# The second block's exits: the sum into the residual on GpSimd instead of VectorE

## The edit

In the five exits that have a next sublayer, VectorE no longer does `added`. It signals each product of a tile with the root (`y_part`; the last tile signals the bank's release, as before). GpSimd waits for that signal, adds the tile into the residual, and signals `y_sum`, for which VectorE's `scaled` of the tile already waited. In GpSimd's program the eight sums stand behind the splits of the four weight blocks that the next sublayer begins with. The last exit is as it was.

```diff
--- before.py
+++ after.py
@@ -1376,7 +1376,7 @@
     "vectors_in", "vectors_turned", "modulation", "h_split", "square", "square_taken", "y_scaled", "y_square",
     "y_cross", "mean_ready", "root_ready", "root_spread", "tanh", "hidden", "m_in", "gate_out0",
     "gate_out1", "gate_in0", "gate_in1", "y_sum", "dve_step", "tables", "pre_std", "post_ready", "scaled", "new_mean",
-    "h_high", "y_added", "out_turned", "out_written")
+    "h_high", "y_added", "y_part", "out_turned", "out_written")
 MIXER_SIGNALS = dict(
     params_in=192, dt_spread=1, tanh_r=1, tanh_x=1, sines=2, r_ready=1, x_ready=1, angle_ready=1, c_rows=64,
     c_turned=2, b_powers=2, b_turned=8, c_powers=2, k_taps=2, m_cleared=1, u_out=16, u_in=128, injected=4, states=4,
@@ -1394,7 +1394,7 @@
         self.s = {x: self.sem(x) for x in SECOND_SIGNALS}
         self.s.update(mixer)
         self.since = {x: n * layer for x, n in MIXER_SIGNALS.items()}
-        self.bank_used = None
+        self.bank_used, self.y_ready, self.y = None, None, None
 
 
 def second_block(nc, block, mem, consts, own, prev, after, carried, out, bank, xT, xh, xl, l, mod_b, norm_pre,
@@ -1574,6 +1574,8 @@
         for label, b in (("sq2", 7), ("ysq2", 6), ("ycr2", 5), ("post2", 4), ("pre3", 7)):
             hold(label, b)
     own.bank_used = used
+    own.y_ready = [(evac[turn[f"post{i}"][0]], turn[f"post{i}"][1] + 1) for i in range(NSUB)]
+    own.y = y
 
     staged = [0, 0, 0, 0, 0, 1, 0, 1, 0, 1, 0, 1]
 
@@ -1775,14 +1777,29 @@
                 for b in range(4):
                     split_lo(nc, pool, ring, i * 4 + (first + b), b, BLK)
 
-        quads(4, B_G + 4)
+        def residual(of, i):
+
+            for k in range(KT):
+                if k < KT - 1:
+                    pool.wait_ge(of.s["y_part"], 7 * i + k + 1)
+                else:
+                    pool.wait_ge(*of.y_ready[i])
+                nc.gpsimd.tensor_tensor(xT[:, k, :], xT[:, k, :], of.y[:, k, :], ALU.add).then_inc(of.s["y_sum"], 1)
+
+        if prev is not None:
+            residual(prev, 2)
+        quads(4, B_U + 4)
+        residual(own, 0)
+        quads(B_U + 4, B_G + 4)
         for b in range(2):
             split_lo(nc, pool, ring, B_G + 4 + b, b, BLK)
         pool.wait_ge(s["b_turned"], since["b_turned"] + 8)
         nc.gpsimd.memset(Mt[:, :, :].rearrange("p g c -> p (g c)"), 0.0).then_inc(s["m_cleared"], 1)
         for b in range(2, 4):
             split_lo(nc, pool, ring, B_G + 4 + b, b, BLK)
-        quads(B_G + 8, B_END)
+        quads(B_G + 8, B_IN[1] + 4)
+        residual(own, 1)
+        quads(B_IN[1] + 4, B_END)
 
     @block.tensor
     def _(pe):
@@ -2451,6 +2468,8 @@
                 ins = V.tensor_tensor(y[:, k, :], y[:, k, :], held(label), MUL)
                 if k == KT - 1:
                     read(ins, label)
+                elif i < EXITS:
+                    ins.then_inc(s["y_part"], 1)
                 else:
                     step.mark(ins)
                     at[k] = step.n
@@ -2478,13 +2497,11 @@
                     added(k)
                 dve.wait_ge(s["y_sum"], 8 * i + KT)
                 return
-            added(0)
             dve.wait_ge(s["root_spread"], 2 * i + 3 - E0)
             scaled(0)
             for k in range(KT):
                 if k + 1 < KT:
                     part(k + 1)
-                    added(k + 1)
                     scaled(k + 1)
                 low(i + 1, k)
             to, to_i = stage(i + 1)
```

## The program it belongs to

```python
def pre(x_in, i):
    return rms_norm(x_in, norm_pre[l, i]) * (1.0 + mod[:, i, 1]) + mod[:, i, 0]

def post_add(x_in, y, i, res_w):
    return x_in + res_w * mod[:, i, 2] * rms_norm(y, norm_post[l, i])

x = post_add(x, swiglu(pre(x, 0), ffn_w_in[l, 0], ffn_w_out[l, 0]), 0, FFN_RES)
y = token_mixer(pre(x, 1), ...)
x = post_add(x, y, 1, 1.0)
x = post_add(x, swiglu(pre(x, 2), ffn_w_in[l, 1], ffn_w_out[l, 1]), 2, FFN_RES)
```

## The kernel as it stood

| | |
|---|---|
| median of 3 runs | 3380.43 us (3380.31 to 3387.36) |
| profiled execution, its own time | 3376.51 us |
| its span | 3374.6 us |
| TensorE (PE) busy | 3227.2 us, 96% |
| TensorE weight load (PEld) busy | 2543.4 us, 75% |
| VectorE (DVE) busy | 2096.6 us, 62% |
| ScalarE (ACT) busy | 1182.3 us, 35% |
| GpSimd (POOL) busy | 1334.4 us, 40% |
| chain that ended last | PE 57%; DVE 7%; DMA 2%; POOL 1% |

### Profiler output for the unedited kernel

One profiled execution on the slowest core, in us unless ns is written; L12 is line 12 of the kernel. 1 busy time (PEld: TensorE's weight loads), 2 busy tenths in 40 slices (PEclk: granted clock), 3 DMA queues, 4 the chain that ended last, 5 costly groups with the idle time before them and its releaser, 6 DMA issues.

```text
span 3374.6 us, 43762 instructions
## 1 busy us (share of the span) xinstructions
PE 3227.2 (96%) x16074; PEld 2543.4 (75%) x16074; DVE 2096.6 (62%) x2758; ACT 1182.3 (35%) x1808; POOL 1334.4 (40%) x565
## 2 busy tenths in 40 slices
PE   8999999999996999989998999999998999989998
PEld 6666787666785888878677888878887876878887
DVE  3877785877785444899378543464459974784422
ACT  3354423354423222433343222432233334332233
POOL 3302343312341445634143444634464431634454
PEclk8999999999997999999999999999998999999999
DMA  4524482534472332476333332333335771423322
GB/s 131 163 85 122 131 248 79 158 91 122 131 225 59 108 99 81 98 114 99 67 94 94 100 93 83 103 93 93 92 87 90 120 111 32 134 82 95 96 83 75
DMA packets 577891, 359.50 MB, mean 107 GB/s; under 512 B 48898, under 2 KB 528588, under 8 KB 577484
## 3 DMA queue, kind: packets, MB, share of 16 engines
q1 hardware_dynamic: 573908, 351.02, 40.4%
q10 hardware_dynamic: 3832, 6.42, 0.5%
HBM read 344.53 MB, written 10.49 MB: 105 GB/s over the span
## 4 chain that ended last, share of the span: by engine, by line
PE 57%; DVE 7%; DMA 2%; SPq 1%; ACT 1%; POOL 1%; issue 1%; ACTq 0%; POOLq 0%; DVEq 0%
PE bank L158 18%; PE bank L159 17%; PE bank L160 17%; DMA w_raw<-in_mix_w_in_dram 2%; SPq L1724 1%; POOL w_lo L152 1%; DVE xT L2463 1%; PE bank L2029 1%; PE bank L2008 1%; DVE w_s L2348 1%; PE bank L2041 0%; PE bank L1988 0%; DVE z_s L2348 0%; DVE y_s L2451 0%; DVE th_s L2470 0%
## 5 line engine op out<-in xcount | busy, mean ns | idle before, releaser
L152 POOL TENSOR_TENSOR w_lo<-w_raw,w_hi 128x1024 fp32r<-128x1024 f32 (+2 forms) x552 | 1326.5, 2409 | 2004.6 <-ACT w_hi L144 1998.9
L158 PE MATMUL bank<-xh,w_lo 128*128 128x512 f32 x2432 | 973.5, 400 | 46.7 <-DVE xl L2428 27.7
L159 PE MATMUL bank<-xl,w_hi 128*128 128x512 f32 x2432 | 956.5, 393 | 0.0
L160 PE MATMUL bank<-xh,w_hi 128*128 128x512 f32 x2432 | 956.0, 393 | 0.0
L144 ACT ACTIVATE w_hi<-w_raw 128x1024 fp32r<-128x1024 f32 (+2 forms) x552 | 565.8, 1027 | 785.3 <-PE bank L160 674.1
L158 PEld LDWEIGHTS bank<-xh,w_lo 128*128 128x128 f32 x2432 | 462.6, 190 | 164.5 <-issue 48.7
L159 PEld LDWEIGHTS bank<-xl,w_hi 128*128 128x128 f32 x2432 | 463.0, 190 | 98.1 <-issue 4.3
L160 PEld LDWEIGHTS bank<-xh,w_hi 128*128 128x128 f32 x2432 | 462.3, 190 | 98.1
L158 PE MATMUL bank<-HH_s,w_lo 128*128 128x512 f32 x704 | 274.2, 389 | 0.0
L160 PE MATMUL bank<-HH_s,w_hi 128*128 128x512 f32 x704 | 273.9, 389 | 0.0
L159 PE MATMUL bank<-HL_s,w_hi 128*128 128x512 f32 x704 | 273.9, 389 | 0.0
(11 more groups left out here) (509 smaller groups left out, 4393.8 us busy)
## 6 DMA issues: line engine op xcount, KB each, us to landing
w_raw<-in_ffn_w_in_dram SPq DMA_DIRECT2D x176, 512.0 KB, 3.8
m_raw_l<-in_mod_w_dram SPq DMA_DIRECT2D x128, 512.0 KB, 4.9
w_raw<-in_w_in_dram SPq DMA_DIRECT2D x80, 512.0 KB, 4.0
w_raw<-in_mix_w_in_dram SPq DMA_DIRECT2D x64, 512.0 KB, 10.1
w_raw<-in_ffn_w_out_dram SPq DMA_DIRECT2D x64, 384.0 KB, 3.4
w_raw<-in_ffn_w_out_dram SPq DMA_DIRECT2D x64, 320.0 KB, 3.2
m_half_l<-in_mod_w_dram SPq DMA_DIRECT2D x32, 256.0 KB, 2.7
w_raw<-in_w_out_dram SPq DMA_DIRECT2D x16, 512.0 KB, 4.9
```

The costliest lines, as they stand in the source:

```text
L152: nc.gpsimd.tensor_tensor(ring.lo[s][:, 0:width], ring.raw[s][:, 0:width], ring.hi[s][:, 0:width].bitcast(F32), ALU.subtract).then_inc(rin ...
L158: nc.tensor.matmul(out, wl, xh, start=start, stop=False)
L159: nc.tensor.matmul(out, wh, xl, start=False, stop=False)
L160: return nc.tensor.matmul(out, wh, xh, start=False, stop=stop)
```

## Measured

The edit cost 0.7% of the run time.

The changed kernel takes 3404.72 us (median of 6 runs, 3398.96 to 3410.51), beside 3381.06 us for the kernel before (6 runs): 1.007 times as long, 95% interval 1.0053 to 1.0086, so 23.7 us more. The profiled executions have spans of 3374.6 us before and 3405.2 us after; 5.8 of those 30.6 us were there at the start of the first changed exit, ahead of which the change does nothing.

The account below looks back on a forecast made before the run. It took VectorE's tile, about 3.6 us, to set the exits' pace, no longer hidden by TensorE. Head (0.75 + 0.83) and rate (+4) gave about 5.5 us an exit, 27 in five, less 1: 3406 us, between 3396 and 3419.

Parts of the forecast that it names:

- VectorE's order: In each tile of an exit, VectorE's scaling stands right behind the same tile's product and would wait for GpSimd's sum between.
- The sum takes about 1.3 us on GpSimd: GpSimd's sum of one tile, taken as 1.3 us, between half of its 128x1024 time (1.18) and its 128x512 mean (1.45).
- Two handovers of 0.13 us each, 3.6 us a tile: Per tile, sum plus two VectorE-GpSimd handovers: 1.55 us for 0.72, so VectorE's tile goes from 2.77 to about 3.6 us.
- The head comes 1.6 us later: Start of an exit: first sum, behind GpSimd's split, ends 0.75 us later; the second sum adds 0.83 us.
- The slower pace of the tiles costs 4 us an exit: Eight tiles of an exit, from first low part to TensorE's end: 27.3 us instead of about 23.3, so +4.
- 5.5 us an exit, 27 us in five: Head and slower tile rate together: about 5.5 us for each changed exit, 27 us over the five.
- Later waits swallow about 1 us: Waits on transfers may absorb some of the exits' delay; 1 us taken off the total for it.

## Review

### Why the prediction was right, and what its terms were worth

The forecast was 3406 us, slower; 3404.72 us came. The main cause is the one that was named: VectorE's order. The scaling of a tile stands right behind the product of the same tile, so while GpSimd makes the sum between them VectorE has nothing to do. GpSimd's sum takes 1.28 us and VectorE stands 1.39 us for it, instead of working 0.69 us. A tile took 3.40 us instead of 2.77, more than the 2.72 us of TensorE's products for it. With the sum left on GpSimd and VectorE's product moved one tile ahead, a tile took 2.51 us and the kernel 3378.06 us beside 3383.42 us before the change: the cost vanished from the total by a change of order alone. At the exits it fell from 18.1 to 4.1 us in the traces.

Point by point:

- *The sum takes about 1.3 us on GpSimd.* It took 1.278 us on the mean of 40. The page "GPSIMD Engine Reference" of the Trainium skill, section 3.1, puts an elementwise fp32 sum with N=2048 on GpSimd at 1.96 times VectorE's time; for the 512 columns here it was 1.28 against 0.69 us, 1.85 times, which comes near.
- *Two handovers of 0.13 us each, 3.6 us a tile.* Too much: GpSimd started 0.08 us after the product's end (1455.83 to 1455.91) and VectorE 0.03 us after the sum's (1457.19 to 1457.22). A tile took 3.40 us.
- *The head comes 1.6 us later* (0.75 for the first sum behind GpSimd's split, 0.83 for the second). From the start of the first product with the root to the end of the first low part it was 8.00 us instead of 6.73: 1.3 us.
- *The slower pace of the tiles costs 4 us an exit.* It cost 2.3. VectorE finished its eight tiles 29.32 us after the first product instead of 24.21, 5.1 us late. TensorE ended its products of these tiles at 34.42 to 34.44 us in each of the five exits, instead of 30.43 to 31.08 (mean 30.81): 3.6 us with the head. Two errors. With the handovers too dear, the forecast put the last low part 22.5 us after the first, where it came 21.3 after it (and the products behind it took 5.1 us, not 4.8). And the time of these products before the change was taken as 23.3 us from the first low part, where it was 23.7 in this exit and 24.1 on the mean of five: TensorE stands 4.7 to 5.5 us before them and begins them at the lower clock, and how long it stays there varies (granted clock 0.5, that is 1.2 GHz, up to 9.9 us after the first product with the root in the first exit and 11.2 in the fourth; from there 1.0, 2.4 GHz). In the kernel after, VectorE sets the end and this variation is gone.
- *5.5 us an exit, 27 us in five.* It was 3.6 and 18.1.
- *Later waits swallow about 1 us.* This step failed, and by its sign. Behind the exits of the first feed-forward sublayer the mixers took 2.6 and 2.8 us more, 5.4 in all, since there VectorE's lateness is paid a second time. Its long preparation of the mixer's powers follows the exit at once, and its last result, the table `T1i`, was ready just in time before. In the kernel before (VectorE, GpSimd's split beside it, then TensorE's turning, that is transposing, of the tables `T1r` and `T1i`):

```profile
1556.61 2.02 DVE L2680 TENSOR_TENSOR T1i_s<-tt_s,tt_s 128x1792 f32<-128x1792 f32 x1
1557.23 3.63 POOL L152 TENSOR_TENSOR w_lo<-w_raw,w_hi 128x1024 fp32r<-128x1024 f32 x1 [2.54 <-ACT w_hi L144]
```

```profile
1559.20 1.97 PE L1958 MATMUL bank<-tables_sb,T1r_s 128*128 128x128 f32 x16
1561.00 1.91 PE L1958 MATMUL bank<-tables_sb,T1i_s 128*128 128x128 f32 x16
```

and after (GpSimd and VectorE, ScalarE, TensorE):

```profile
1567.11 3.90 POOL L152 TENSOR_TENSOR w_lo<-w_raw,w_hi 128x1024 fp32r<-128x1024 f32 x1 [2.26 <-ACT w_hi L144]
1568.83 4.06 DVE L2697 TENSOR_TENSOR T1i_s<-tt_s,tt_s 128x1792 f32<-128x1792 f32 x1
```

```profile
1572.93 2.06 ACT L2273 ACTIVATE Btr_s<-bank 128x512 f32<-128x512 f32 x4 [3.45 <-DVE T1i_s L2697]
```

```profile
1568.76 1.97 PE L1975 MATMUL bank<-tables_sb,T1r_s 128*128 128x128 f32 x16
1573.67 3.38 PE L1975 MATMUL bank<-tables_sb,T1i_s 128*128 128x128 f32 x16 [2.94 <-ACT Btr_s L2273]
```

Before, `T1i` was done 0.6 us ahead of TensorE's first turning; after, 4.1 us behind it, ScalarE waits 3.45 us for it before it empties the banks, and TensorE 2.94 us. With VectorE's own sums kept in the two exits ahead of a mixer's preparation, this wait was gone and the kernel cost 9.8 us over the one before; with GpSimd's sums in those two alone, it was there at full size, and the kernel again cost 9.8 us. What the wait costs is less sure than that it is there: the mixers took 5.4 us more in the changed kernel's trace, but 1.6 with GpSimd's sums in those two exits alone and 1.8 with the sums of tiles 2 to 7 on GpSimd, where TensorE waited less later in the mixer.

So the total came out close because the exits were put 9 us too dear (27 us forecast, 18.1 measured) and the mixers' 5.4 us were left out, with 1 us taken off for waits that did the opposite. The direction and the mechanism were right; the nearness of the number is luck, as errors of opposite sign largely cancelled.

A head that starts late is not the cause by itself: with the first two tiles' sums back on VectorE, so that TensorE started as early as before, the kernel still took 15.6 us more than the one before. Nor, at the exits, is it the contention of the two engines: in the changed kernel VectorE mostly stands still while GpSimd adds, and its low parts keep 0.75 us; where they do overlap, in the version with the product ahead, they take 1.33 us and the kernel is no slower than before.

In the mixer the contention has a part. When `T1i` started in the changed kernel, a split of GpSimd had been under way for 1.7 us (1567.11 against 1568.83), and `T1i` took 4.06 us; in the kernel before, the split started 0.6 us behind `T1i`, which kept its 2.02 us. So of the 4.7 us by which `T1i` slipped against TensorE's first turning, 2.0 are this stretch, and 2.7 are the lateness of VectorE beyond that of TensorE. This also accounts for a wait that did not shrink: with the sums of tiles 2 to 7 alone on GpSimd, VectorE was 3.85 us late at an exit's last tile instead of 5.1, yet the two waits came to 5.9 us again. TensorE was less late by as much (it came to the first turning 1.2 us sooner, and VectorE to `T1i` 1.2 us sooner), and a split was again under way, so that `T1i` took 4.07 us. This is read from the traces; no run moved the split alone.

### What to carry to other kernels

When you move an operation to an idle engine, look at what the engine that gave it up has to do in its program at that place: if it only waits for the result, it has gained nothing. Put at least one independent tile between what it hands over and what it takes back; in this kernel the same slower engine then cost nothing in the total. Price such a change by the pace of the whole tile (handover, operation, handover), against the lead that the consumer has, and then follow the late engine beyond the stage: its next long chain may have no slack either. When a total agrees with a forecast, compare it stage by stage before believing its terms.

### What the runs showed of the hardware

- The handover between VectorE and GpSimd by a semaphore was short wherever the receiver stood waiting: 0.08 us from VectorE's product to GpSimd's sum and 0.03 from the sum to VectorE's scaling, in 35 of the 40 tiles; the first tile of each exit is the exception.
- VectorE operations with two inputs in SBUF waited out a GpSimd operation that reads SBUF and had started first, whatever their own size. `T1i` above took 4.06 us behind a split that was under way and 2.02 ahead of one that started later. In the version with the product ahead a 128x16 operation beside a split of GpSimd's shows as 2.31 us, where its neighbour before the split took 0.18:

```profile
1471.65 0.18 DVE L2365 TENSOR_TENSOR w_s<-v_r_s 128x16 f32<-128x16 f32 x1
1471.86 2.31 DVE L2365 TENSOR_TENSOR w_s<-v_i_s 128x16 f32<-128x16 f32 x1
```

```profile
1471.73 4.76 POOL L152 TENSOR_TENSOR w_lo<-w_raw,w_hi 128x1024 fp32r<-128x1024 f32 x2 [10.71 <-ACT w_hi L144]
```

The page "SBUF — State Buffer" of the Trainium skill, section "Who interferes with whom", states that a VectorE instruction with two SBUF inputs contends with a GpSimd instruction that reads SBUF, and that issue order decides which of the two blocks; the lines agree. The product and the scaling, which read one of their inputs from PSUM, kept 0.68 and 0.73 to 0.75 us beside GpSimd's sum.
